# Moving side loads and merging reciprocals in a hybrid attention and MLP layer on eight cores

**Profile.** How to read it: one execution, slowest core, us unless ns; L and a number is a source line. 1 busy time by engine, 2 the same in 40 slices (tenths; PEclk the granted TensorE clock), 3 DMA queues, 4 the chain that set the end, 5 groups by cost and what they waited for, 6 DMA issues and landing times.

```text
span 3294.7 us, 55308 instructions; the slowest of 8 cores (3271.7 to 3294.7 us)
## 1 busy us (share of the span) xinstructions
PE 3139.7 (95%) x20347; PEld 1806.2 (55%) x20347; DVE 1390.0 (42%) x2201; ACT 1308.0 (40%) x2150; POOL 268.2 (8%) x427
## 2 busy tenths in 40 slices
PE   5899998999788899999999999999999999999999
PEld 2344443444555566666666665444566666665444
DVE  4354542443899944444444444000144444442000
ACT  4335442345889842234444444000144444441000
POOL 1123220000000013310000000000000000000000
PEclk8999999999999999999999999999999999999999
DMA  8443438021877455544444444667344444464654
GB/s 190 129 153 126 131 101 154 27 72 37 239 203 210 165 134 162 176 108 78 77 73 73 74 87 84 166 138 148 82 74 74 74 76 77 78 109 92 139 129 94
DMA packets 124085, 380.01 MB, mean 115 GB/s; under 512 B 15408, under 2 KB 65968, under 8 KB 105392
## 3 DMA queue, kind: packets, MB, share of 16 engines
q0 software_dynamic: 29792, 185.22, 30.6%
q1 hardware_dynamic: 94032, 191.26, 19.2%
HBM read 473.06 MB, written 67.51 MB: 164 GB/s over the span
## 4 chain that ended last, share of the span: by engine, by line
PE 83%; DMA 6%; DVE 4%; issue 3%; ACT 3%; SPq 1%; DVEq 0%; ACTq 0%; POOL 0%; POOLq 0%
PE pp L1422 36%; PE pp L1435 18%; PE pp L1399 6%; PE pp L531 5%; PE pp L523 5%; PE pp L555 3%; PE pp L545 3%; DMA raw<-strip 3%; PE pp L1058 2%; ACT PT L1102 2%; PE pp L1040 2%; DMA xr<-xT 1%; DMA wub<-w_up 1%; DVE PT L1136 1%; DVE PT L1150 1%
## 5 line engine op out<-in xcount | busy, mean ns | idle before, releaser
L1422 PE MATMUL pp<-H,wub 128*128 128x343 bf16 x8448 | 1239.2, 310 | 13.2 <-DMA wub<-w_up 8.8
L1422 PEld LDWEIGHTS pp<-H,wub 128*128 128x128 bf16 x8448 | 824.6, 98 | 427.6 <-issue 14.4
L1475 ACT ACTIVATE uy<-pp 128x343 f32<-128x343 f32 x528 | 241.9, 458 | 959.2 <-PE pp L1422 941.3
L1435 PE MATMUL pp<-gT,wdb 128*128 128x512 bf16 x2816 | 610.0, 380 | 4.7 <-DVE rt L1538 4.7
L1525 DVE SCALAR_TENSOR_TENSOR uy<-uy,sb_cw,uy 128x1024 f32<-128x1024 f32 x176 | 226.1, 1285 | 661.7 <-ACT uy L1477 661.7
L1435 PEld LDWEIGHTS pp<-gT,wdb 128*128 128x128 bf16 x2816 | 275.9, 98 | 338.2 <-issue 7.3
L1477 ACT ACTIVATE uy<-pp,sb_cb,sb_cw 128x343 f32<-128x343 f32 x528 | 334.4, 633 | 0.0
L1102 ACT ACTIVATE PT<-pp,sb_bias 128x1024 bf16<-128x1024 f32 (+1 forms) x320 | 310.9, 1059 | 38.2 <-PE pp L1040 37.5
L1538 DVE TENSOR_TENSOR rt<-pp,rt 128x512 f32<-128x512 f32 x64 | 44.2, 692 | 560.7 <-PE pp L1435 539.0
L1058 PE MATMUL pp<-vh,PT 128*128 128x129 bf16 x2368 | 191.3, 220 | 45.7 <-DVE PT L1150 26.4
L1528 DVE SCALAR_TENSOR_TENSOR uy<-uy,sb_cw,uy 128x1024 f32<-128x1024 f32 x176 | 226.1, 1285 | 19.1 <-DVE uy L1525 0.9
(11 more groups left out here) (118 smaller groups left out, 2439.7 us busy)
## 6 DMA issues: line engine op xcount, KB each, us to landing
wub<-w_up POOLq DMA_DIRECT2D x88, 1024.0 KB, 9.3
wdb<-w_down POOLq DMA_DIRECT2D x32, 1408.0 KB, 10.8
xr<-xT SPq DMA_DIRECT2D x64, 512.0 KB, 8.4
xt<-xto SPq DMA_DIRECT2D x48, 343.0 KB, 3.6
x_s<-x1r POOLq DMA_DIRECT2D x24, 686.0 KB, 5.1
rt<-x_s SPq DMA_DIRECT2D x32, 514.5 KB, 5.4
out<-rt SPq DMA_DIRECT2D x32, 512.0 KB, 11.2
mrow<-mk_s SPq DMA_DIRECT2D x8, 1920.0 KB, 9.5
```

The costliest lines, as they stand in the source:

```text
L1422: ins = pe.matmul(ps[b][:, 0:CH], wub[x % 2][:, gv, dc, :], H[:, dc, CH * c:CH * c + CH], start=(dc == 0), stop=(dc == 15))
L1435: ins = pe.matmul(ps[6 + v % 2][:], wdb[y % 2][:, j, :], gT[:, j, 512 * c:512 * c + 512], start=(j == 0), stop=(j == NJ - 1))
L1475: act.activation(out=ub[i][gv][:, CH * c:CH * c + CH], in_=ps[b][:, 0:CH], func=AF.Copy).then_inc(s_ue, 1)
```

**Timings so far.**

- median of 3 runs: 3303.1 us (3298.93 to 3470.36)
- profiled execution, its own time: 3295.75 us
- its span, slowest core: 3294.7 us (3271.7 to 3294.7 over the cores)
- busy share: TensorE, VectorE, ScalarE: 95%, 42%, 40%
- chain that ended last: TensorE, DMA: 83%, 6%
- 490 to 560 us, end of the projections of keys and values: TensorE busy: 57.94 of 70.00 us, DMA share 0.98
- 870 to 1170 us, attention: TensorE, VectorE, ScalarE busy: 258.58, 274.01, 268.16 of 300.00 us

**Computes.**

```python
def multiscale_pool(p, pool_w, pool_scale):
    ...
    for g, w in enumerate(POOL_WINDOWS):          # 2, 4, 8, 16
        ...
        mixed = (cg[:, 1:] - cg[:, start]) / count - pf[:, :, sl]
        outs.append(jnp.einsum('bsc,cd->bsd', mixed.astype(p.dtype), pool_w[g]))
    return jnp.concatenate(outs, axis=-1) * pool_scale

def reference(x, attn_norm_g, w_in, q_norm_g, k_norm_g, rel_bias, pool_w, pool_scale,
              w_out, ffn_norm_g, w_up, conv_w, conv_b, w_down):
    ...
        h = rms_norm(x, attn_norm_g[l])
        proj = h @ w_in[l]
        q, k, v, p = jnp.split(proj, [ATTN_WIDTH, 2 * ATTN_WIDTH, 3 * ATTN_WIDTH], axis=-1)
        q = rms_norm(heads(q), q_norm_g[l])
        k = rms_norm(heads(k), k_norm_g[l])
        a = moba_attention(q, k, heads(v), rel_bias)   # own block of 256 keys and the top 3 earlier ones
        m = multiscale_pool(p, pool_w[l], pool_scale[l])
        x = x + jnp.concatenate([a, m], axis=-1) @ w_out[l]
        x = x + conv_ffn(rms_norm(x, ffn_norm_g[l]), w_up[l], conv_w[l], conv_b[l], w_down[l])
```

**Change tried.** The loads of the strips' pieces (`bl`) go from SyncE's queue to GpSimd's, and the first goes from unit 8 to unit 20, the pieces then following every 8/3 units instead of every 3. The tables for routing and pooling (`gmask`, `own`, `corr`) are loaded at unit 112 instead of after unit 127. In attention one reciprocal covers both banks of a finished block, and both products then follow it; before, the first bank was divided from the last pair but one on. TensorE waits for the ones columns of the values at its first product with values, no longer at its first score.

```diff
+        after(20, ("bl", 0))
         for j in range(40):
-            after(8 + 3 * j, ("bl", j))
-            after(10 + 3 * j, ("bs", j))
+            after(20 + 8 * (j + 1) // 3, ("bs", j))
+            if j < 39:
+                after(20 + 8 * (j + 1) // 3, ("bl", j + 1))
+        after(112, ("tables",))
...
-                elif st[0] == "bl":
-                    j = st[1]
-                    if j:
-                        sp.wait_ge(s_bs, j)
-                    sp.dma_start(out=raw[:], in_=strip_d[j // 5, :, 384 * (j % 5):384 * (j % 5) + 384]).then_inc(d_bl, 16)
...
-                elif st[0] == "late":
+                elif st[0] == "tables":
 
                     sp.wait_ge(s_mm, last_u[6, 3] + 1)
...
+                elif st[0] == "bl":
+                    j = st[1]
+                    if j:
+                        pool.wait_ge(s_bs, j)
+                    pool.dma_start(out=raw[:], in_=strip_d[j // 5, :, 384 * (j % 5):384 * (j % 5) + 384]).then_inc(d_bl, 16)
...
-                for b in range(2):
-                    late.setdefault(min(m + 1, NP - 1), []).append(("nr", slot_end[m], m, b))
+                late.setdefault(min(m + 1, NP - 1), []).append(("nr", slot_end[m], m))
...
         def prog_pe():
-            pe.wait_ge(s_vz, 6)
...
+                    if m == 0:
+                        pe.wait_ge(s_vz, 6)
...
-                                pe.wait_ge(s_nr, 4 * f - 2 + 2 * (t // 2))
+                                pe.wait_ge(s_nr, 3 * f - 1 + t // 2)
...
-                    pe.wait_ge(s_nr, 8 * g + 8)
+                    pe.wait_ge(s_nr, 6 * g + 6)
...
-                    _, f, m, b = st
-                    dve.wait_ge(s_pv, m + b)
-                    if f >= 4 and b == 0:
+                    _, f, m = st
+                    dve.wait_ge(s_pv, m + 1)
+                    if f >= 4:
                         dve.wait_ge(s_tp, (f - 4) // 2 + 1)
-                    dve.reciprocal(out=rec[f % 2][:, 2 * b:2 * b + 2], in_=acc[:, b, :, 128]).then_inc(s_nr, 1)
-                    dve.wait_ge(s_nr, 4 * f + 2 * b + 1)
-                    dve.tensor_tensor(out=on[f % 4][:, 2 * b:2 * b + 2, :], in0=acc[:, b, :, 0:128],
-                                      in1=rec[f % 2][:, 2 * b:2 * b + 2].unsqueeze(2).to_broadcast([128, 2, 128]),
-                                      op=ALU.mult).then_inc(s_nr, 1)
+                    dve.reciprocal(out=rec[f % 2][:].rearrange("p (b t) -> p b t", b=2), in_=acc[:, :, :, 128]
+                                   ).then_inc(s_nr, 1)
+                    dve.wait_ge(s_nr, 3 * f + 1)
+                    for b in range(2):
+                        dve.tensor_tensor(out=on[f % 4][:, 2 * b:2 * b + 2, :], in0=acc[:, b, :, 0:128],
+                                          in1=rec[f % 2][:, 2 * b:2 * b + 2].unsqueeze(2).to_broadcast([128, 2, 128]),
+                                          op=ALU.mult).then_inc(s_nr, 1)
```

**After the run.** Run time stayed within half a per cent, down by 0.29%.

The changed kernel takes 3289.17 us (median of 7 runs) against 3300.64 us of the kernel before in as many runs: a ratio of 0.9971, with a 95% interval of 0.9959 to 0.9983, so 0.3% faster, some 10 us. The forecast was 3291 us. (A few runs in which the cores of a die were clocked down are left out of all ratios here, and of the times in the experiments.) Timed again on another chip, the ratio was 0.9974 (0.9949 to 1.0).

A forecast was written before the change was run, and what follows sets the result against it. TensorE, busy for 95% of the span, was taken to bound the kernel. Terms of 9 + 2.5 + 0.5 - 3 = 9 us won, of 3300, gave 3291 us, between 3278 and 3304.

The forecast's parts named there:

- the wait for the ones: Start of attention: TensorE's wait for the ones columns goes away there, returning under 1 us.
- The end of the projections: End of first stage's projections: last strip pieces reach ScalarE sooner, TensorE waits less for first pooling eviction; 8 to 11 us won.
- The first piece: Early first stage: with the first strip piece at unit 20, its hold on ScalarE and TensorE goes; 2 to 3 us won.
- The single reciprocal: Attention, 32 blocks: one operation saved each, but the first bank's head start is lost; 2 to 5 us lost.
- The tables: Routing and pooling tables, loaded earlier: only spare VectorE idle time; no size given.
- The strongest other way: Pieces hold ScalarE as long, nothing won at projections' end, 32 blocks lose 0.5 us each: 3315 us; no chance of its own.

**Why the prediction was right, and which of its terms were not.**

The total was right: 3291 us were forecast, 3289.17 us measured, and the signs of all terms were as forecast. The main cause of the outcome: two sets of waits in the first stage shrank, worth 7.3 us up to the first pooling matmul and 5.8 us from there to attention, and a later division of finished blocks took 5.5 us back. Of the sizes only the small one, for the wait for the ones, held.

- **The end of the projections, forecast at 8 to 11 us, gave 5.8** (with the wait for the ones, which lies in the same stretch). The step was that the last strip pieces, loaded on GpSimd's queue with the weights, reach ScalarE sooner, so that TensorE waits less for the first pooling eviction. It was right: that wait fell from 11.47 to 2.15 us on the slowest cores, from 9.1 to 1.5 us in the median of the eight. With only the loads put back on SyncE's queue, it was 10.47 us again on the slowest core, and the stretch to attention 4.8 us longer. The last piece, expected at about 542 us instead of 554 us, came at 539.1 us, 15.0 us sooner, but 5.7 us of that are the earlier start of the whole stretch on the slowest cores; counted from the first pooling matmul it came 9.3 us sooner, not 12. The reason was also a little different from the one forecast: ScalarE still waits 14 to 17 us for each late piece, but one piece slips in between two sets of weights and is used 3.95 us after its issue. The size first came out as forecast: the shorter wait gave 7.6 us, and the matmuls up to the first product with the pooling weights took 22.3 us of TensorE's time instead of 24.35 us, at a granted clock of 1.00 instead of 0.87, together 9.6 us (medians). What the forecast left out is the next wait. TensorE now comes to that product earlier than the pooling weights, which are last in the same queue: a wait of 1.0 to 4.4 us on the eight cores (median 2.85), with another 1 us lost between there and attention. With these weights put ahead of the others the stretch became 4.3 us shorter, and with that the 5.8 us would be 10.1, inside what was forecast.
- **The first piece, forecast at 2 to 3 us, stands for a stretch that won 7.3.** The forecast read one wait of TensorE, 2.13 us ahead of unit 16 on the slowest core. On the eight cores that wait was 0.9 to 5.8 us, and with it gone unit 16 starts some 3.5 us earlier in the median. The step left out a second place in the middle of the projections: two pieces in turn were issued on SyncE's queue behind loads of x. The timeline of before shows it:

```profile
297.65 0.61 ACT L672 ACTIVATE sx<-raw,sb_nb 128x384 bf16<-128x384 f32 x1 [15.28 <-DMA raw<-strip]
...
308.93 0.61 ACT L672 ACTIVATE sx<-raw,sb_nb 128x384 bf16<-128x384 f32 x1 [6.83 <-DMA raw<-strip]
...
310.29 0.38 PE L573 MATMUL pp<-sqb,sb_ones_b 128*128 128x512 bf16 x1 [1.81 <-ACT sqb L625]
310.69 5.30 PE L523 MATMUL pp<-hnX,W 128*128 128x512 bf16 x16
```

  TensorE waited 1.81 us there, and the 16 matmuls that followed took 5.30 us instead of 3.62, at a granted clock of 0.68. The windows of 250 to 370 us, before and after, on the slowest cores, show that this is gone:

```profile
250.00:370.00 120.00, 118.16 (x547) 53.55 (x546) 60.93 (x114) 54.96 (x83) 33.32 (x50) 0.99 0.41 135
```

```profile
250.00:370.00 120.00, 120.00 (x566) 54.94 (x564) 62.52 (x116) 58.61 (x89) 40.75 (x65) 1.00 0.42 138
```

  Nineteen matmuls more in the same time, at 0.216 us each, are an estimated 4.1 us on the slowest cores; in the median of the eight, units 60 to 75, of 16 matmuls each, took 57.9 us instead of 60.8, so 2.9 us. Either half of the change cures both places: with the pieces on SyncE's queue at the new units, and with the old units on GpSimd's queue, no core has that wait ahead of unit 16, and in the window above TensorE was busy for 119.4 to 120.0 us. The remaining 1 us of the 7.3 is not placed. What the new units add once the queue is changed (0 to 3 us by two traces, 3 to 5 us by the times) stays open.
- **The single reciprocal, forecast to lose 2 to 5 us, lost 5.5.** The mechanism was right in its first step: the first bank's division no longer starts before the last pair is done, and the next pair's products end 0.35 us later in a block that is not the first of its head, as estimated (0.3 to 0.4 us). The step from there to the total failed: it said that only part of this would show, because VectorE and ScalarE are near 90% busy. The delays add up almost in full. What made the sum smaller than 32 times 0.35 us, 11 us, is that not every block is delayed: the first block of each head, where VectorE comes late to the division anyway, ends 0.17 to 0.52 us sooner with one reciprocal less, and the sum over the blocks is 5.2 us, where 3 us had been put in. VectorE's idle time ahead of the reciprocals rose from 4.3 to 19.6 us, while its busy time in attention fell by only 5.2 us (322.2 to 317.0, medians). With two reciprocals a block put back alone, attention fell from 362.5 to 358.0 us and the kernel took 0.9959 of the time before, instead of 0.9971.
- **The wait for the ones, forecast at under 1 us, gave 0.7**: TensorE's idle time ahead of the first score went from 2.69 to 2.02 us, and what is left of it is the end of the stage before.
- **The tables, forecast to spare only idle time.** VectorE's first pooling sum used to wait for `corr` until 559.25 us, 4.6 us after ScalarE's first eviction; now it follows that eviction at once, at 540.89 us. No wait of TensorE on it is seen in either trace. Loading them late alone was not tried, so this is argued and not shown.
- **The strongest other way**, that the pieces behind the weights would hold ScalarE just as long, so that nothing is won there, and all blocks lose 0.5 us each, did not come. ScalarE's single waits did stay as long, but there was one fewer of them; and three blocks in four lost about 0.35 us, the fourth none.

That the total came within 2 us is in part luck, for the errors cancelled: 3 us too much for the end of the projections, 5 us too little for the waits before it, 2.5 us too little for the loss. The sum also started from a round 3300 us, where the time on record was 3303.1 us; in more runs it was 3300.64 us.

**What to carry to other kernels.**

Before two small operations are merged, ask what the first of them was waiting for: a merged one starts when the later of its inputs is ready. Here that cost about 0.35 us in every block in which VectorE had been ahead of TensorE, and gained up to 0.52 us where VectorE came late anyway; 5.2 us of VectorE work saved cost 5.5 us of time in all. When a wait is taken away, follow TensorE to its next load in the same queue, since it now arrives sooner there; the order of loads in a queue should be the order in which they are needed. And look for a side load's waits over its whole period and on all cores, not only at its first and its last piece on the slowest core, counting the slow matmuls behind each wait as well as the wait.

**What the runs showed of the hardware that was not expected.**

A load of 196 KB beside a stream of weights took as long on a queue of its own (14.14 us from issue to use, with the loads on SyncE's queue) as behind weights in theirs (16.45 and 13.92 us, in the changed kernel), and 3.95 us when it was issued just ahead of the next weights.

TensorE's clock made the waits dearer than the waits rows say: after 11.47 us of idleness it ran at 0.50 for 5 us, doing 12 matmuls in 4.90 us of work that take 2.59 us at 0.216 us each, which is another 2.3 us. Short waits went either way: after 2.15 us the clock of the next 4.50 us was 1.00 on one core, after 2.16 us at the same place on another it was 0.66 over 5.00 us, and after 1.81 us in the kernel before it was 0.68 over the 16 matmuls that followed.
